# Gathered rows in quarters behind every U block, in place of halves behind every second

## What was changed

`gather` takes the list of 512-column parts that it does. In the second pass a half is split into its two parts, and one U block comes between them; the wait for the transfer stands before the first part, and the count that frees the buffer behind the second. The groups behind the pass call `gather` as before.

```diff
-                def gather(n, half):
+                def gather(n, half, parts=(0, 1)):
                     b, q4, toks = groups[n]
-                    if half == 0:
+                    if half == 0 and parts[0] == 0:
                         pe.wait_ge(s_w, n + 1)
                         if q4 == 0 and b >= 1:
                             pe.wait_ge(s_f, b)
                     u = 2 * n + half
-                    pe.wait_ge(s_in[u % BUFS], 64 * (u // BUFS + 1))
-                    for e in range(2):
+                    if parts[0] == 0:
+                        pe.wait_ge(s_in[u % BUFS], 64 * (u // BUFS + 1))
+                    for e in parts:
                         for c in range(4):
                             mm = pe.matmul(ps[32 * c:32 * c + 32, 4 + 2 * half + e, :], W[:, n % 2, c, :],
                                            bufs[u % BUFS][:, c, 512 * e:512 * e + 512],
                                            start=(q4 == 0), stop=(q4 == last_q[b]), tile_position=(0, 32 * c))
-                    mm.then_inc(s_sum, 1)
+                    if parts[-1] == 1:
+                        mm.then_inc(s_sum, 1)
 
                 spread(0)
                 pick(0)
                 for n in range(32):
                     late(4 * n)
-                    gather(n, 0)
+                    gather(n, 0, (0,))
                     late(4 * n + 1)
+                    gather(n, 0, (1,))
                     spread(n + 1)
                     late(4 * n + 2)
-                    gather(n, 1)
+                    gather(n, 1, (0,))
                     late(4 * n + 3)
+                    gather(n, 1, (1,))
                     if n < 31:
                         pick(n + 1)
```

## The computation

```python
def one_block(i):
    xs = lax.dynamic_slice_in_dim(hf, i * tb, tb, axis=0)
    ei = lax.dynamic_slice_in_dim(e_idx, i * tb, tb, axis=0)     # the 128 experts of a token
    gi = lax.dynamic_slice_in_dim(gate, i * tb, tb, axis=0)
    act = jax.nn.gelu(jnp.einsum('td,thkd->thk', xs, peer_u[ei]))
    return jnp.einsum('thk,thkd->td', gi * act, peer_v[ei])
```

## Where the time went without the edit

| | |
|---|---|
| median of three runs | 3029.7 us |
| profiled execution, own time | 3034.55 us |
| span of its trace | 3032.9 us |
| TensorE (PE) busy | 2785.7 us, 92% |
| U products of the second pass (L2207) | 4096 records, 503.9 us |
| gathered rows (L2253) | 2112 records, 300.2 us |
| indirect transfers issued by GpSimd (L2167) | 528 |
| mean granted TensorE clock | 0.941 |

### Its profile

The page is one execution under the profiler, slowest core; times in us unless marked ns, Lnnn a source line. Parts: engine busy times, 40 slices in busy tenths (PEclk is TensorE's granted clock), DMA queues, the critical chain, the costliest instruction groups (busy, mean ns, idle before and its releaser), DMA issues. The chain is left out here.

```text
span 3032.9 us, 49014 instructions
## 1 busy us (share of the span) xinstructions
PE 2785.7 (92%) x19982; PEld 2196.6 (72%) x19982; DVE 809.0 (27%) x2510; ACT 334.6 (11%) x854; POOL 524.3 (17%) x590
## 2 busy tenths in 40 slices
PE   8999998977999957999999999999999999987777
PEld 7886887856444546877899999998888888843334
DVE  2114745658000201021171551001111111122222
ACT  1011100027000200111012111100000000000000
POOL 0000000000000110000000000113333333366774
PEclk9999998968999978998999999999999999988888
DMA  5343330016366475443467878989999999999998
GB/s 214 140 151 125 141 147 1 1 61 196 125 200 199 149 227 170 170 206 138 153 237 276 292 275 295 370 329 414 414 414 414 415 414 409 396 360 398 400 406 322
DMA packets 184631, 770.75 MB, mean 254 GB/s; under 512 B 20721, under 2 KB 52082, under 8 KB 138258
## 3 DMA queue, kind: packets, MB, share of 16 engines
q1 hardware_dynamic: 90146, 473.67, 42.6%
q0 software_dynamic: 78480, 285.25, 23.9%
q10 hardware_dynamic: 15840, 9.44, 1.1%
HBM read 758.81 MB, written 17.85 MB: 256 GB/s over the span
## 5 line engine op out<-in xcount | busy, mean ns | idle before, releaser
L2167 POOL DMA_INDIRECT tail<-in_peer_v,rows x528 | 496.1, 940 | 1376.1 <-DVE rows L2431 755.8
L2207 PEld LDWEIGHTS ps<-xT,ring 128*128 128x128 f32 x4096 | 483.2, 190 | 53.7 <-issue 53.7
L2207 PE MATMUL ps<-xT,ring 128*128 128x136 f32 x4096 | 503.9, 281 | 0.0
L2180 PE MATMUL ps<-xT,ring 128*128 128x128 f32 x4096 | 458.5, 275 | 0.0
L2180 PEld LDWEIGHTS ps<-xT,ring 128*128 128x128 f32 x4096 | 457.8, 192 | 0.4 <-issue 0.2
L2253 PE MATMUL ps<-tail,W 128*32 128x512 f32 x2112 | 300.2, 695 | 47.5 <-DMA tail<-in_peer_v,rows 47.4
L1267 PE MATMUL ps<-pages,head 128*128 128x512 f32 x512 | 227.2, 600 | 0.8 <-PEq L1042 0.8
L2253 PEld LDWEIGHTS ps<-tail,W 128*32 128x32 f32 x2112 | 61.2, 121 | 208.4 <-issue 111.5
L2457 DVE TENSOR_SCALAR hot<-ps,con 128x512 f32<-128x512 f32 x66 | 49.5, 751 | 515.2 <-PE ps L2221 515.1
L2461 DVE SCALAR_TENSOR_TENSOR junk<-con,jT,ps 128x128 f32<-128x128 f32 x264 | 76.1, 344 | 408.1 <-PE ps L2234 305.6
L1267 PEld LDWEIGHTS ps<-pages,head 128*128 128x128 f32 x512 | 96.1, 191 | 120.9 <-issue 120.9
(11 more groups left out here) (515 smaller groups left out, 2759.6 us busy)
## 6 DMA issues: line engine op xcount, KB each, us to landing
ring<-in_peer_u SPq DMA_DIRECT2D x256, 1024.0 KB, 7.8
ring_in<-in_w_in SPq DMA_DIRECT2D x48, 1024.0 KB, 4.8
pages<-in_k_pages SPq DMA_DIRECT2D x128, 384.0 KB, 3.7
head<-in_w_out SPq DMA_DIRECT2D x16, 1024.0 KB, 4.8
ring<-in_peer_wq SPq DMA_DIRECT2D x16, 1024.0 KB, 4.8
tail<-in_peer_v,rows POOLq DMA_INDIRECT x528
o_win<-in_win SPq DMA_DIRECT2D x2, 4088.0 KB
vpages<-in_slc_v SPq DMA_DIRECT2D x56, 128.0 KB, 3.3
```

Of the source, the lines that this page charges most:

```text
L2167: pool.indirect_dma_start(out=bufs[u % BUFS][:, c, :], out_offset=None, in_=table, in_offset=bass.IndirectOffsetOnAxis(ap=rows[:, t:t + 1] ...
L2180: mm = pe.matmul(ps[:, k, 0:P], ring[:, k, c * P:(c + 1) * P], hf[:, c, 0:P], start=(c == 0), stop=(c == KC - 1))
L2207: mm = pe.matmul(ps[:, j % 2, 0:TB], ring[:, k, c * P:(c + 1) * P], hf[:, c, P:T], start=(c == 0), stop=(c == KC - 1))
```

## Measured

Run time stayed within half a per cent, up by 0.44%.

The changed kernel takes 3045.76 us (median of 20 runs, 3033.63 to 3051.67) against 3030.19 us (20 runs, 3023.71 to 3037.97). The ratio is 1.0044, with a 95% interval from 1.0035 to 1.0054: slower by 10.6 to 16.4 us, by 15.6 us between the medians. The profiled execution took 3045.2 us, with a span of 3043.5 us (before 3034.55 and 3032.9).

The account below looks back on a forecast made before the run. TensorE, busy without slack, was taken to set the pace of the second pass over U. An added 0.35 us for each of 64 halves, 22.4 us, on 3029.7 gave 3052 us, range 3041 to 3059.

Parts of the forecast that it names:

- Buffers that come free later cost nothing.: Second pass: buffers come free some 5 us later, out of about 30 us that three give; no wait expected.
- 0.35 us for each half.: Second pass: splitting a half adds 0.14 us plus 0.21 for the second quarter's entry, for each of 64 halves.
- The quarters: Second pass: a quarter-group run takes 1.00 us, two take 2.00 in place of a half's 1.86; entry 0.21 more.
- No product waits for them there.: Second pass, 161.00 us stretch: transfers at 414 GB/s run close to their limit, but no product waits for them.
- The part behind the pass is unchanged code.: Behind the second pass over U: the code there is unchanged; no separate time was given for it.
- The way to not slower: the gaps are an artefact of modelled ends, or hide.: Second pass: gaps come from modelled record ends, or smaller runs hide in blocks' overlap; about 3030 us; within 0.3%: 0.10.

## Afterwards

### Why the prediction was right, and where its size was off

The main cause: a visit to the four narrow strips in the middle of full-width products costs TensorE time beside the strips' own passes (0.43 us for each of a product's two records), and the change makes four visits in a group where there were two. The two added visits cost 0.58 us a group, 0.29 us each in the mean: a group of the second pass takes 20.68 us in place of 20.10, 18 us over the pass. The time rose from 3030.19 to 3045.76 us by the medians, and by 10.6 to 16.4 us by the ratio's interval. The forecast was 3052 us, 22.4 more than before, with a range from 3041 to 3059.

- *Buffers that come free later cost nothing.* Right. With whole halves moved behind the second and fourth blocks the kernel took 3029.94 us, a ratio of 0.9998 (0.9982 to 1.0014).
- *0.35 us for each half.* Too high: the trace has 0.58 us a group, 0.29 a half. The quarters came out as forecast (0.99 to 1.00, entry 0.20 to 0.21). The forecast took every added run to stand between U blocks, but one is now followed by `spread` and one by `picks`. The picks take 0.89 us either way; the spread takes 0.29 us between two U blocks and 0.19 behind a run of strips. That is 0.10 of the 0.12 us that a group falls short of 0.70; the 0.12 make about 4 us over the pass. Why the spread takes less there is not shown: its bf16 weights also load faster (with the extra full-width products, where single loads show, one took 0.10 us, and one of the picks' float32 loads 0.19).
- *"No product waits for them there."* This was read from one stretch and carried over the pass, and there it failed. Before, two groups in the last quarter of the pass waited for gathered rows and lasted 21.78 and 23.25 us, 4.8 us above the usual 20.10. A group needs 8.39 million bytes of U blocks and rows: the order before needs 417 GB/s to keep its 20.10 us, and its trace shows 414; the changed kernel needs 406 and has no such wait. So of the 18 us that TensorE pays, the pass shows 12.7. With half the load of U, where neither order waits, the two passes differ by 17.6 us and the times by 17.5. The lengths are those of one trace each: in the times, the order before was no faster with half the load beyond noise (a ratio of 0.9996, 0.9981 to 1.0012), so how much the waits give back in a usual execution stays open.
- *The part behind the pass is unchanged code.* It shortened by 1.3 us in the traces, and the last group is 0.44 us shorter than before, as the last quarter fills time that had been idle at the pass's end.
- *The way to not slower: the gaps are an artefact of modelled ends, or hide.* It fell: the gaps were read from starts, and they show again in the times of whole runs. The kernel with extra strips took 14 us (medians) to 17 us (ratios) longer than the one with extra full-width products, where 0.58 us a group makes 18.6.

### What to carry to other kernels

Count the changes between tiling widths, not the products alone: on a TensorE without slack each added visit to narrow strips cost 0.29 us here, while a full-width product in the same place cost only its passes, so gather the narrow work into few long runs. Price a new interruption by what stands on both sides of it after the change: an added run ahead of the picks cost about 0.34 us, one ahead of the spread about 0.24 (0.20 to 0.21 at its entry and 0.13 to 0.14 behind its passes, less 0.10 at the spread). And where transfers run close to their limit, divide the bytes of one period by its length and compare that with the rate in the trace, and look for waits over the whole stage, not in one clean stretch: a slower engine can give some of them back.

### What was not expected of the hardware

The transfers sustain 414 GB/s at a share of 1.02 for hundreds of microseconds without a wait, and then two groups come 1.68 and 3.15 us late. The 8.39 million bytes of a group in 20.10 us would be 417 GB/s, so the transfers may lose a little ground in every group until a wait shows. At 407 GB/s no wait shows in 662 us. A full-width product with 512 moving columns behind a U block costs its two passes of 0.43 us and nothing else. The start of the pass, after code that no run changed, lies anywhere from 2000.72 to 2008.46 us in the traces, half of what the change costs, so effects of 5 us are seen in a pass's length and hardly in the times.
